# A decoder block with retrieved experts on eight cores: x loaded once, 128-token chunks, eight homes for weight tiles, heads in four groups, U and V gathers by turns

### What does this kernel compute?

```python
# block 1
proj = rms_norm(x, pre_mix_norm) @ w_in
q, k, v = split(silu(conv4(proj_qkv)))                  # 4 heads of 128, q and k L2-normed
# gated delta rule: within a chunk of c tokens
a_mat = eye(c) + where(strict, (k*beta) @ k.T * decay, 0)
u, w = solve(a_mat, v*beta), solve(a_mat, k*beta*exp(gc))
v_new = u - w @ s
o     = (q*exp(gc)) @ s + (q @ k.T * decay) @ v_new
s     = s * exp(gc[-1]) + (k*exp(gc[-1]-gc)).T @ v_new  # from chunk to chunk
# beside it HGRN2 of 4 heads (gated linear attention)
h = x + rms_norm(mix @ w_out, post_mix_norm)
h = h + rms_norm(square(relu(rms_norm(h) @ w_mlp_up)) @ w_mlp_down)
h = h + rms_norm(p @ w_ple_proj) * sigmoid(h @ w_ple_gate)
# block 2
proj = rms_norm(h) @ w_in_2; y = [short_conv(...), conformer_conv31(...)]
h = h + norms(y) @ w_out_2
xf = rms_norm(h); q = xf @ peer_w_q                      # 8 heads x 2 halves of 128
s1, s2 = q[..., :128] @ keys[:, 0].T, q[..., 128:] @ keys[:, 1].T
idx, gates = top16 of (top16(s1) + top16(s2)), softmax   # 128 experts a token
out = sum(gelu(u[idx] . xf) * gates * v[idx])            # u, v: 16384 x 1024
h = rms_norm(h + out)
```

### What was edited?

- The copy of x with a token on each partition (1.05 MB) is no longer loaded; ScalarE squares the transposed x in place and TensorE sums the squares by products with a column of ones. The transposed x and the first weight tile are loaded in smaller pieces, in another order.
- The delta rule's chunks have 128 tokens: the inverse of the 128x128 matrix is put together from the two 64x64 inverses and one lower block, and one state step is left of three.
- h is turned in two halves, each in a bank of its own and copied out alone; where h is the sum of an old and a new part, TensorE adds the two parts in the bank, the new one with its scale as a diagonal matrix.
- Eight tiles of the stream (two of the output product, six of the MLP) go to homes outside the ring, in areas of the arena that the recurrences have left; the waits for these areas stand in SyncE's queue between the pairs 62 to 66.
- The experts' heads are routed in four groups of two, each group's scores standing twice on the partitions; a group needs four query tiles. The gathers run U then V within a group (8 and 8), in all 36 slots of the ring, at most 12 under way; the V products start after the 12th dot product. Two subtractions go from GpSimd to VectorE. One gather of 16 rows is issued ahead of all others.

```diff
-GR = 12
-NG = 2
+NG = 4
 HEADS_G = PEER_H // NG
-PAIRS = OWN // 2
+PAIRS = OWN // 4
+GATHER_SEMS = 12
 GATHERS = NG * PAIRS
+GATHER_ORDER = [(v, n) for g in range(NG) for v in range(2) for n in range(g * PAIRS, (g + 1) * PAIRS)]
...
+HOME_OUT = (G_OUT + KD - 2, G_OUT + KD - 1)
+HOME_KEYS, HOME_LATE, HOME_X = (64, 65), (70, 71), (72, 73)
+HOMED = HOME_OUT + HOME_KEYS + HOME_LATE + HOME_X
+RING_ORDER = [g for g in range(G_END) if g not in HOMED]
+RING_END = len(RING_ORDER)
...
+        homes = dict(zip(HOMED, (arena[:, 0:D], arena[:, D:2 * D], arena[:, 6 * D + KD:7 * D + KD], arena[:, 3 * D:4 * D],
+                                 ivals.rearrange("p t n -> p (t n)"), lm_flat,
+                                 arena[:, 4 * D + KD:5 * D + KD], arena[:, 5 * D + KD:6 * D + KD])))
+        diag_r = attA.rearrange("p h n -> p (h n)")[:, 0:P]
...
+        def gather_slot(v, n):
+            return (RING_END + GATHER_ORDER.index((v, n))) % R
+
+        def rows_full(v, n):
+
+            g = GATHER_ORDER.index((v, n))
+            first = 16 if g % GATHER_SEMS == GATHER_SEMS - 1 else 0
+            return gather_full[g % GATHER_SEMS], first + 16 * (g // GATHER_SEMS + 1)
...
-            sp.dma_start(x_first[:, 0:KD + 2 * T], xT_in[:, 0:KD + 2 * T]).then_inc(x_in_sem[0], 16)
-            sp.dma_start(x_first[:, KD + 2 * T:], xT_in[:, KD + 2 * T:]).then_inc(x_in_sem[1], 16)
+            def load_x(first, end, done):
+                at, to = (KD + first * T if first else 0), KD + end * T
+                sp.dma_start(x_first[:, at:to], xT_in[:, at:to]).then_inc(done, 16)
+
+            load_x(0, 1, x_in_sem[0])
+            sp.dma_start(ring[:, 0, 0:HALF], stream_in[0][:, 0:HALF]).then_inc(S["tile0_then_out2_in"], 16)
+            sp.wait_ge(x_in_sem[0], 16)
+            sp.dma_start(ring[:, 0, HALF:], stream_in[0][:, HALF:D]).then_inc(S["tile0_rest"], 16)
+            load_x(1, 2, x_in_sem[1])
             sp.dma_start(ring[:, 1, :], stream_in[0][:, D:]).then_inc(slot_full[0], 16)
-            sp.dma_start(cols[:, :], cols_in).then_inc(S["cols_in"], 16)
+            load_x(2, 4, x_in_sem[2])
...
-            for g in range(2, G_END, 2):
-
-                if g >= R:
-                    sp.wait_ge(tiles_done, g - R + 2)
-                at = g % R
+            for p in range(2, RING_END, 2):
+                g = RING_ORDER[p]
+                if g == 6:
+                    sp.dma_start(consts[:, 3 * P:], consts_in[:, 3 * P:]).then_inc(S["consts_then_out5_in"], 16)
+                if p == 62:
+                    sp.wait_ge(S["vn_full"], 2)
+                    sp.wait_ge(S["kdec_done"], 1)
+                    sp.dma_start(arena[:, 0:2 * D], stream_in[HOME_OUT[0] // 2]).then_inc(S["tile0_then_out2_in"], 16)
+                    sp.wait_ge(S["kk_full"], 3)
+                    sp.dma_start(homes[HOME_KEYS[0]], stream_in[HOME_KEYS[0] // 2][:, 0:D]).then_inc(S["cols_then_out4_in"], 16)
+                if p == 64:
+                    sp.wait_ge(S["hstate_full"], 1)
+                    sp.dma_start(homes[HOME_KEYS[1]], stream_in[HOME_KEYS[0] // 2][:, D:]).then_inc(S["consts_then_out5_in"], 16)
+                if p == 66:
+                    sp.wait_ge(S["o_full"], 1)
+                    sp.dma_start(homes[HOME_LATE[0]], stream_in[HOME_LATE[0] // 2][:, 0:D]).then_inc(S["late_in"], 16)
+                    sp.dma_start(homes[HOME_LATE[1]], stream_in[HOME_LATE[0] // 2][:, D:]).then_inc(S["late_in"], 16)
+                    sp.wait_ge(tiles_done, G_ZG + KD)
+                    sp.dma_start(arena[:, 4 * D + KD:6 * D + KD], stream_in[HOME_X[0] // 2]).then_inc(S["xsum_then_out6_in"], 16)
+                if p >= R:
+                    sp.wait_ge(tiles_done, RING_ORDER[p - R + 1] + 1)
+                at = p % R
...
-                    sp.dma_start(xw.rearrange("p t d -> p (t d)"), x_in).then_inc(S["x_tok"], 16)
...
+                    pe.wait_ge(S["ksq_out"], KD)
+                    for t in range(NT):
+                        for i in range(KD):
+                            mm = mm_(bank[2][:, t:t + 1], xraw[:, i, t * P:(t + 1) * P], ones[:, 0:1], start=i == 0, stop=i == KD - 1)
+                    mm.then_inc(S["xsum_then_out6_in"], 1)
...
+            for c in range(NC):
+                at = c // NH * P
+                mm = mm_(bank[7][L:P, c * CH:(c + 1) * CH], kT[:, c % NH, at + CH:at + P], kT[:, c % NH, at:at + CH], start=True, stop=True)
+            mm.then_inc(S["kk_full"], 1)
...
-            def state_keys(n):
-                pr = rows_of(n)[1]
-                pe.wait_ge(S["st_out"], n)
+            first64, last64 = slice(0, L), slice(L, P)
+            pe.wait_ge(S["t_out"], INV_LEVELS - 1)
+            for c in range(NC):
+                mm = mm_(bank[4][first64, c * CH:(c + 1) * CH], tsb[first64, c, :], xinv[first64, c, :], start=True, stop=True)
+            mm.then_inc(S["t_full"], 1)
+
+            def lower_times_late():
+
+                pe.wait_ge(S["xy_done"], INV_LEVELS)
+                for c in range(NC):
+                    mm = mm_(bank[7][first64, c * CH:(c + 1) * CH], below[last64, c, :], y_late[last64, c, :], start=True, stop=True)
+                mm.then_inc(S["t_full"], 1)
+
+            def early_times_lower():
+
+                pe.wait_ge(S["xy_done"], INV_LEVELS + 2)
+                pe.wait_ge(S["xinv_done"], INV_LEVELS)
+                for c in range(NC):
+                    mm = mm_(bank[4][first64, c * CH:(c + 1) * CH], xinv[first64, c, :], tsb[first64, c, :], start=True, stop=True)
+                mm.then_inc(S["d_full"], 1)
+
+            def state_keys():
+
+                pe.wait_ge(S["st_out"], 1)
                 for hd in range(NH):
-                    mm = mm_(bank[4][pr, hd * P:(hd + 1) * P], kT[:, hd, n * CH:(n + 1) * CH], state[:, hd, :], start=True, stop=True)
+                    for c in range(2):
+                        mm = mm_(bank[4][c * L:(c + 1) * L, hd * P:(hd + 1) * P], kT[:, hd, P + c * L:P + (c + 1) * L], state[:, hd, :],
+                                 start=True, stop=True)
                 mm.then_inc(S["ks_full"], 1)
 
-            def new_values(n):
-                t, pr = rows_of(n)
-                if n:
-                    pe.wait_ge(S["rhs_done"], n)
+            def new_values(t):
+                if t:
+                    pe.wait_ge(S["rhs_done"], 1)
                 else:
-                    pe.wait_ge(S["xy_done"], INV_LEVELS)
+                    pe.wait_ge(S["t_out"], INV_LEVELS)
                     pe.wait_ge(S["vb_done"], 1)
                 for hd in range(NH):
-                    mm = mm_(bank[5][pr, hd * P:(hd + 1) * P], yinv[pr, t * NH + hd, :], rhs[pr, t, hd * P:(hd + 1) * P],
-                             start=True, stop=True)
+                    o = slice(hd * P, (hd + 1) * P)
+                    mm_(bank[5][first64, o], yinv[first64, t * NH + hd, :], rhs[first64, t, o], start=True, stop=True)
+                    mm = mm_(bank[5][last64, o], y_late[:, t * NH + hd, :], rhs[:, t, o], start=True, stop=True)
                 mm.then_inc(S["vn_full"], 1)
...
             qh_tiles(0, 2)
-            next_state(0)
+            lower_times_late()
             qh_tiles(2, 4)
+            early_times_lower()
 
             pe.wait_ge(S["qrow_out"], 1)
             for hd in range(NH):
                 mm = nc.tensor.transpose(bank[6][:, hd * P:(hd + 1) * P], qrow[:, hd * P:(hd + 1) * P], ident)
             mm.then_inc(S["qtr_full"], 1)
-            state_keys(1)
+            new_values(0)
...
+            def half_done(half, turn):
+                pe.wait_ge(S["xT_out"], 2 * turn + half + 1)
+
+            def turned(turn, k):
+                if k % 4 % 2 == 0 and k < 4:
+                    half_done(k // 2, turn)
+                return kview(xT, k)
...
+            def turn_base():
+
+                for j in range(4):
+                    mm_(bank[6 + j // 2][:, j % 2 * P:(j % 2 + 1) * P], tr_rows(h, j), ident, start=j % 2 == 0, stop=False)
+
+            def turn_rest(half, by):
+                for j in range(2):
+                    mm = mm_(bank[6 + half][:, j * P:(j + 1) * P], tr_rows(tmp, 2 * half + j), by, start=False, stop=j == 1)
+                mm.then_inc(S["tr_full"], 1)
+
             for k in range(KD):
-                rows_tile(4, tile(G_OUT + k), kview(xT, k), k == 0, k == KD - 1).then_inc(tiles_done, 1)
+                rows_tile(4, tile(G_OUT + k), turned(0, k), k == 0, k == KD - 1).then_inc(tiles_done, 1)
                 if k == 1:
...
+            turn_base()
             pair_mean(N_MIXED)
-            pe.wait_ge(S["h_done"], 1)
-            transposed(6, h[:, :])
-            pair_mean(N_PRE_MLP)
+            pe.wait_ge(S["turn_in"], 4)
+            for half in range(2):
+                turn_rest(half, diag_r)
...
+            def query_tile(g, j):
+                w = tile(G_WQ + 4 * g + j)
+                for q in range(4):
+                    odd, hd = q // 2, q % 2
```

(130 more changed lines are left out.)

509 lines of the change are left out of this document (258 added, 251 removed).

### What did one profiled run look like?

The page is one execution under the profiler, slowest core; times in us unless marked ns, Lnnn a source line. Parts: engine busy times, 40 slices in busy tenths (PEclk is TensorE's granted clock), DMA queues, the critical chain, the costliest instruction groups (busy, mean ns, idle before and its releaser), DMA issues.

```text
span 414.3 us, 5298 instructions; the slowest of 8 cores (406.5 to 414.3 us)
## 1 busy us (share of the span) xinstructions
PE 337.1 (81%) x2146; PEld 146.0 (35%) x2146; DVE 152.0 (37%) x375; ACT 70.4 (17%) x129; POOL 90.8 (22%) x102
## 2 busy tenths in 40 slices
PE   7899998999999879999996797878608666566694
PEld 3688554556465423333332234433201000011111
DVE  0112776242284321201102236434699777400001
ACT  1041572125731100000001111322210000000000
POOL 0010006400100110000000000122375565566540
PEclk9899999999999996999998999997955555555589
DMA  7999999999956657999999999999399999999991
GB/s 204 294 341 333 241 352 327 341 328 341 342 202 189 220 199 258 314 330 336 330 346 331 339 342 335 334 345 338 130 286 314 313 325 321 323 323 314 312 346 59
DMA packets 22937, 123.22 MB, mean 297 GB/s; under 512 B 2688, under 2 KB 3200, under 8 KB 12672
## 3 DMA queue, kind: packets, MB, share of 16 engines
q1 hardware_dynamic: 13264, 88.60, 64.9%
q0 software_dynamic: 9216, 33.56, 25.4%
q10 hardware_dynamic: 432, 0.72, 0.7%
HBM read 122.61 MB, written 0.13 MB: 296 GB/s over the span
## 4 chain that ended last, share of the span: by engine, by line
PE 22%; DMA 19%; issue 11%; POOL 11%; DVE 4%; POOLq 0%; ACT 0%; SPq 0%; DVEq 0%
PE psum L383 17%; DMA ring<-in_stream 17%; POOL ring L1165 10%; DMA ring<-in_u,arena 3%; PE psum L378 1%; PE psum L399 1%; DVE ring L1592 1%; PE psum L767 0%; PE psum L665 0%; PE psum L602 0%; PE psum L689 0%; PE psum L390 0%; PE psum L688 0%; PE psum L407 0%; POOLq L1165 0%
## 5 line engine op out<-in xcount | busy, mean ns | idle before, releaser
L390 PE MATMUL psum<-ring,arena 128*32 128x256 f32 x448 | 45.1, 504 | 23.5 <-DMA ring<-in_v,arena 15.6
L383 PE MATMUL psum<-ring,xT 128*64 128x512 f32 x256 | 61.1, 627 | 1.8 <-DMA ring<-in_stream 1.0
L866 PE MATMUL psum<-arena 128*128 128x512 bf16 x64 | 32.1, 606 | 26.1 <-DVE ring L1592 25.2
L1592 DVE SCALAR_TENSOR_TENSOR ring<-ring,psum 128x1024 f32<-128x1024 f32 x32 | 38.4, 1219 | 8.3 <-DMA ring<-in_u,arena 5.8
L1165 POOL DMA_INDIRECT ring<-in_u,arena x32 | 32.4, 1012 | 31.8 <-PE psum L390 13.8
L383 PE MATMUL psum<-ring,arena 128*64 128x512 f32 x160 | 37.3, 597 | 0.0
L1165 POOL DMA_INDIRECT ring<-in_v,arena x32 | 32.1, 1002 | 20.7 <-issue 20.1
L425 PE MATMUL psum<-arena,ring 128*128 128x256 f32 x128 | 31.1, 400 | 3.5 <-DMA ring<-in_stream 1.9
L383 PEld LDWEIGHTS psum<-ring,xT 128*64 128x64 f32 x256 | 18.3, 144 | 37.7 <-issue 34.3
L390 PEld LDWEIGHTS psum<-ring,arena 128*32 128x32 f32 x448 | 11.6, 124 | 54.6 <-DMA ring<-in_v,arena 38.2
L469 PE MATMUL psum<-ring,arena 128*128 128x512 f32 x64 | 29.7, 602 | 0.0
(11 more groups left out here) (325 smaller groups left out, 350.5 us busy)
## 6 DMA issues: line engine op xcount, KB each, us to landing
ring<-in_stream SPq DMA_DIRECT2D x78, 1024.0 KB, 28.6
consts<-in_consts SPq DMA_DIRECT2D x1, 1049.5 KB, 21.2
arena<-in_x SPq DMA_DIRECT2D x1, 1024.0 KB, 16.2
arena<-in_keys SPq DMA_DIRECT2D x2, 512.0 KB, 33.0
arena<-in_xT SPq DMA_DIRECT2D x1, 768.0 KB, 9.6
rows<-in_rows SPq DMA_DIRECT2D x2, 384.0 KB, 31.0
ring<-in_stream ACTq DMA_DIRECT2D x1, 512.0 KB, 7.5
ring<-in_stream SPq DMA_DIRECT2D x1, 512.0 KB, 12.4
```

What stands on the lines that cost most here:

```text
L383: mm = mm_(bank[b][c * L:(c + 1) * L, :], lhsT, w[:, c * HALF:(c + 1) * HALF], start=first, stop=last)
L390: mm = mm_(bank[b][rs, 0:QUART], lhsT, w[:, q * QUART:(q + 1) * QUART], start=first, stop=last)
L866: mm = mm_(psum[n % 2][:, c * HALF:(c + 1) * HALF], part_sum[:, n % PAIRS, :], xparts[:, c * HALF:(c + 1) * HALF], start=True, stop=True)
L1592: V.scalar_tensor_tensor(row, row, 1.0, psum[n % 2][:, :], ALU.mult, ALU.mult, accum_out=dots[:, n:n + 1]).then_inc(S["dot_done"], 1)
```

### What were the times without the change?

| | before |
|---|---|
| time, median of 3 runs (range) | 416.79 us (415.18 to 418.94) |
| the profiled execution's own time | 416.17 us |
| span of its slowest core (3), of all cores | 414.3 us, 406.5 to 414.3 us |
| PE busy (share of the span) | 337.1 us (81%) |
| DVE, ACT, POOL busy | 152.0, 70.4, 90.8 us |
| DMA moved | 123.22 MB, mean 297 GB/s |
| of that the weight stream and small inputs (q1) | 88.60 MB |
| of that the gathers (q0) | 33.56 MB |

### What was expected?

The prediction took the DMA engines to bound the kernel almost everywhere. Front 16, hand-over 6.5 and ends 2 us summed to 24.5 us off 416.8, thus 392 us, between 383 and 402.

### Faster or slower?

The kernel now needs 3.0% less time.

The changed kernel took 403.87 us (median of 4 runs, 403.22 to 406.55) against 416.79 us of the kernel before beside it (median of 3, 415.18 to 418.94), 12.9 us less; the ratio is 0.9698, 95% interval 0.9621 to 0.9775, faster by 9 to 16 us. The forecast of 392 us (383 to 402) had the direction and nearly twice the size.

A forecast was written before the change was run, and what follows sets the result against it.

The forecast's parts named there:

- That the DMA engines bound the kernel: Nearly every slice: DMA engines busy nine tenths or more, some 340 GB/s for weights; standing-still time and bytes count.
- The front: Stretch where the recurrences hold the ring full: idle time and bytes together 20.7 us, of which 16 us expected as gain.
- the four windows: Windows where the recurrences held the ring full: DMA engines idle 7.6, 0.9, 6.9 and 2.2 us, 17.6 us together.
- TensorE frees slots some 4 us sooner: In the recurrences: two state steps less and turns in halves should let TensorE free ring slots some 4 us sooner.
- The homes: While the recurrences hold the ring full: eight homes take 4.19 MB more, 12.3 us of transfers at 340 GB/s.
- The dropped bytes: Dropped x load, 1.05 MB or 3.1 us: alone only fills the ring earlier, pays as far as idle time is closed.
- The hand-over from weights to gathers: Between weight stream and gathers: four groups start the first route about 12 tiles earlier, taking off the 6.5 us lost there.
- The ends: Start gains about 1 us; the 8.7 us without DMA after the last gather gets perhaps 1 us shorter; 2 us together.
- Routing and order: Gather stage: routing costs VectorE twice as much, but dot products have the ring as slack; alternating U and V moves the same bytes.
- the strongest way to a slower kernel: SyncE's queue blocks at a home's wait, or routing delays dots until gathers stall: 425 us; slower by over 1%, chance 0.02.

### Why was the prediction right in direction and wrong in size?

The main cause of the measured 13 us: the DMA engines, which bound this kernel nearly everywhere, stand still less. Between 110 and 180 us their idle time fell from 14.4 to 8.4 us in the mean of the cores, between weights and gathers from 4.1 to 0.3 us, and 1.05 MB less is moved, 3.1 us; the first 20 us lose 1.5 us more than before. That makes 11.4 us of the 12.5 us by which the mean span of the cores fell. This is an account of where the time went and not yet a cause. The causes that were tried one by one are the homes and the early first gather: with the eight homes undone alone the kernel took 404.7 us against 398.9 us beside it, with the first gather held for the second route it took 409.4 us where the changed kernel with 1.05 MB more to load, on the same chip, took 401.5 us.

The main cause of the missing half, with some 5 of its 11.6 us: TensorE's sum of the squares of x. With the x part undone alone (the token copy of x loaded again, 1.05 MB more, and the squares summed by ScalarE) the kernel took 394.0 us against 398.9 us.

- **That the DMA engines bound the kernel, and that idle time and bytes are the account to keep**, was right, and it was the useful part. With the x part or the homes undone beside the changed kernel, the change of idle time and bytes from 110 to 150 us gave the change of the time within 2 us: 8.5 less 3.1 us against 4.9 us for the x part, 7.5 against 5.8 us for the homes.
- **The front: 16 of 20.7 us were to be won** with homes, shorter chains and the dropped bytes. It was 6.0 us of idle time and 3.1 us of bytes. Part of the miss lies in the size of what could be won: the 17.6 us of idle time in the four windows were read from core 3 alone, and the mean of the eight cores was 13.4 us there. The step that failed is "TensorE frees slots some 4 us sooner". The chains and turns did their part, and more than that: from the second group of projections to the output product TensorE took 95.5 us instead of 101.4, and from there to the MLP 11.5 instead of 12.9, 7.3 us together. But the second group itself began 5.2 us later, at 46.5 instead of 41.3 us, and the net was 0.7 us at the output product and 2.1 at the MLP. That the 7.3 us come from the longer chunks and the turns in halves is read from the two traces; neither was undone alone. The prediction had no term for the sum of squares, though the change puts it on an engine that has no idle time from 20 to 130 us. The 16 products of one column took 3.6 us, and the granted clock fell to 0.76 between 33 and 40 us behind them, which made one tile 5.39 us long instead of 3.72. The sum moved off TensorE brings the second group of projections 5.4 us forward (45.7 to 40.3 us), the MLP 5.3 us and the end 4.9 us: nearly one for one. The Trainium skill, "TensorE: Matmul & The Clock Gate", Part 1, says that a monitor sets the clock by how busy the array has been, at half or full rate; the trace agrees on the two rates, 0.50 from 34 to 36 us and 1.00 from 37 us on (core 6). By the profile TensorE was busy for 5.00 of 5.00 us around those products, ahead of the fall.
- **The homes: 12.3 us of transfers in the idle stretch.** They were worth 5.8 us. The forecast took the idle time of before as if it could all be filled, but the homes lie in areas that the recurrences hold until 121 us and later (121.3 us for the first pair on core 6, loaded from 122.9 us on), while the DMA engines run out of work from about 114 us on; most of the 8 to 10 us of standstill between 110 and 130 us stays (with the sum of squares off TensorE, which then uses its tiles 5 us sooner, that stretch too closes, to 1.1 us between 110 and 130 us). From 120 to 150 us, where they can act, they cut it from 10.8 to 3.2 us. The waits of a home stand in SyncE's queue, and the homes go out in the order of that queue, the first right behind the ring pair of 122.8 us. The Trainium skill, "DMA: Bandwidth & Descriptors", section "Anatomy of one DMA — SWDGE (gpsimd) path", says that any wait for a semaphore happens on the issuing sequencer and not on the DMA engines; the trace agrees for SyncE's queue. But these waits were not what the engines stood still for, as the prediction had it: that pair had been waiting for TensorE to use a tile, and it held the first home for up to 1.6 us and not the other way round. Whether the home issued ahead of it gains anything was not tried. Using that tile sooner gained nothing (400.2 against 398.9 us), since TensorE then came later to all that follows.
- **The dropped bytes pay only as far as idle time is closed.** That holds by the traces: with 1.05 MB more loaded in the first 20 us the standstill between 110 and 130 us came out 1.6 to 3.2 us shorter than in the changed kernel, with either of the changed kernel's two traces. On the time, that kernel had no changed kernel beside it; by a third kernel that ran on both chips (the homes undone: 406.15 and 404.73 us) it was 1.2 us slower, an estimate, and not 3.1 us. The same correction sets the kernel with 14 of the 16 products of the sum left out (395.8 us) at 394.4 us, against 394.0 us of the one that loads the 1.05 MB and has no sum on TensorE: dropping the bytes bought nothing that these runs can show. So the x part as a whole, which the forecast counted as a gain of up to 3.1 us, was a loss of 4.9 us.
- **The hand-over from weights to gathers: 6.5 us.** The mechanism was right, the size was read from one core. 6.5 us was the loss of core 3 in one window; over the eight cores the idle time of 280 to 310 us was 1.9 to 6.7 us, 4.1 in the mean, and it fell to 0.3. The gain is 3.8 us.
- **The ends: 2 us.** At the start TensorE won at most 1.0 us where the sum does not eat it (40.3 us with the x part undone against 41.3 us before, on two chips, between which the changed kernel itself differs by 0.8 us), and the DMA engines stood still for 1.5 us more. The tail without DMA on the slowest core was 10.7 us in its last 12 us against 8.7 us before, with the clock at 0.57 against 1.00; in the mean of the eight cores it was 9.5 against 9.1 us, at 0.74 against 0.88. Of the 1 us expected there nothing came.
- **Routing and order.** VectorE's four routes of 10 to 11 us end at 310 us, and the DMA engines went on without a stop through the gathers (about 1 us idle between 300 and 380 us in the mean of the cores); the strongest way to a slower kernel did not come about. What taking U and V by turns does by itself was not tried.

Set together, the forecast's 24.5 us came out as 12.9 us. By the account of idle time and bytes the front gave 9.1 us instead of 16, and some 5 of the 6.9 us that are missing there are the sum of squares; the hand-over gave 3.8 instead of 6.5 us, and the ends gave a loss of 1.9 us instead of a gain of 2 (1.5 us at the start, 0.4 us at the tail). These three miss by 13.5 us, the time by 11.6 us; the 1.9 us between them stay open.

### What carries over to other kernels?

When a change moves work to another engine, price that engine in the stage where the work lands: here a 1.05 MB load, taken off a queue with slack ahead of a standstill, was paid for with 5 us of an engine that had none. Extra buffers are worth the idle time that lies behind the moment at which they come free, not the size of their transfers, so put that moment beside the idle windows before counting. And read an idle stretch on all cores before it goes into a sum; the slowest core is slowest partly because its stretch was long.

### What did the runs show of the hardware?

Sixteen float32 products of 128 rows with a single moving column took 3.6 us of TensorE, as long as the 3.7 us of eight products with 256 columns, and though the engine was busy throughout, the granted clock fell behind them, to 0.76 over the next 7 us in the mean of the cores, a mixture of 1.2 and 2.4 GHz (core 6: 0.50 from 34 to 36 us, 1.00 from 37 us on). With 2 of the 16 products, or none, it stayed at 1.00 (core 7 and the mean of the cores).
